# Other PSUM banks for the convolution's shifts and the attention scores, and activation transfers on SyncE's queue

### What does this kernel compute?

```python
xn = _rms_norm(h, norm_w)
p = jnp.einsum('ntd,de->nte', xn, w_in)
q, k, v, z_a, b, c, hc, z_b, g_a, g_b = jnp.split(p, _split_points(), axis=-1)
q = _rope(_rms_norm(q.reshape(n, t, N_HEADS, HEAD_DIM), q_norm_w), pos)
k = _rope(_rms_norm(k.reshape(n, t, N_KV_HEADS, HEAD_DIM), k_norm_w), pos)
...
o_a = attend(q, k, v, sinks)          # window of 128, banded blocks of 128
u = jnp.where(valid[None, :, None], c * hc, 0)
u_ext = jnp.concatenate([conv_prefix.astype(u.dtype), u], axis=1)
o_b = b * _causal_conv(u_ext, conv_w)  # width 3
br_a = jnp.einsum('nte,ed->ntd', o_a * jax.nn.silu(z_a), w_proj_a)
br_b = jnp.einsum('nte,ed->ntd', o_b * jax.nn.silu(z_b), w_proj_b)
mixed = jax.nn.sigmoid(g_a) * br_a + jax.nn.sigmoid(g_b) * br_b
return h + jnp.einsum('ntd,de->nte', mixed, w_out), k, v, u_ext
```

### What does the change do?

The convolution's shift products alternate between the banks `st0`, `st1` and `ob0`, `ob1`, by unit. Attention scores rotate over `st0`, `st1` and the transposes' bank `tp`. The loads of x, the residual loads and the output stores go from GpSimd's to SyncE's queue. A residual load is issued one unit later than before. The transposes of q are deferred by three units of matmuls in place of two.

```diff
--- before.py
+++ after.py
@@ -256,6 +256,7 @@
         ob = [ps("ob%d" % i, [128, 512]) for i in range(3)]
         HB = [(0, 6), (6, 6), (12, 4)]
         tpv = [(tp, tp.t[:])] + [(b_, b_.t[:].bitcast(BF16).rearrange("p a (b c) -> p (a b) c", c=128)) for b_ in stb]
+        stq = [(b_, b_.t[:]) for b_ in stb] + [(tp, tp.t[:].bitcast(F32).rearrange("p (a b) c -> p a (b c)", b=2))]
         st_free = [False]
         cpy = [0]
 
@@ -443,7 +444,7 @@
 
         def stage_x_load(u):
             xb = rot(xbuf, "xbuf")
-            S.dma(lambda e: e.dma_start(out=xb[:], in_=xin[u * 128:(u + 1) * 128, :]), writes=[xb], queue="pool")
+            S.dma(lambda e: e.dma_start(out=xb[:], in_=xin[u * 128:(u + 1) * 128, :]), writes=[xb])
             return xb
 
         def stage_x_p1(u, xb):
@@ -508,6 +509,11 @@
                     S.dma(lambda e, sq_=sq_: e.dma_start(out=ncs_d[sq_, :, hf * 512:(hf + 1) * 512],
                                                          in_=f[sq_ * 8 + 6:sq_ * 8 + 8, :]), reads=[f])
 
+        shsel = {}
+
+        def flat(b_):
+            return b_[:].rearrange("p a b -> p (a b)") if len(b_[:].shape) == 3 else b_[:]
+
         def pre_b(u, hf):
             s = u % G
             ub = BH[hf][s]
@@ -519,20 +525,23 @@
                 prev, prev_ap = ucarry, ucarry[:, hf * 512:(hf + 1) * 512]
             else:
                 prev, prev_ap = BH[hf][s - 1], BH[hf][s - 1][:]
-            sx, sy = stb[0], stb[1]
-            S.op("pe", lambda: T.matmul(sx[:].rearrange("p a b -> p (a b)"), lhsT=shifts[:, m0 + 0, :], rhs=ub[:],
+            par = ctr.get("shpar", 0)
+            ctr["shpar"] = par + 1
+            sx, sy = (stb[0], stb[1]) if par % 2 == 0 else (ob[0], ob[1])
+            shsel[(u, hf)] = (sx, sy)
+            S.op("pe", lambda: T.matmul(flat(sx), lhsT=shifts[:, m0 + 0, :], rhs=ub[:],
                                         start=True, stop=False), reads=[shifts, ub], writes=[sx])
-            S.op("pe", lambda: T.matmul(sx[:].rearrange("p a b -> p (a b)"), lhsT=shifts[:, m0 + 2, :], rhs=prev_ap,
+            S.op("pe", lambda: T.matmul(flat(sx), lhsT=shifts[:, m0 + 2, :], rhs=prev_ap,
                                         start=False, stop=True), reads=[shifts, prev], writes=[sx])
-            S.op("pe", lambda: T.matmul(sy[:].rearrange("p a b -> p (a b)"), lhsT=shifts[:, m0 + 1, :], rhs=ub[:],
+            S.op("pe", lambda: T.matmul(flat(sy), lhsT=shifts[:, m0 + 1, :], rhs=ub[:],
                                         start=True, stop=False), reads=[shifts, ub], writes=[sy])
-            S.op("pe", lambda: T.matmul(sy[:].rearrange("p a b -> p (a b)"), lhsT=shifts[:, m0 + 3, :], rhs=prev_ap,
+            S.op("pe", lambda: T.matmul(flat(sy), lhsT=shifts[:, m0 + 3, :], rhs=prev_ap,
                                         start=False, stop=True), reads=[shifts, prev], writes=[sy])
 
         def ep_b(u, hf, a):
             s = u % G
             f = FH[hf][s]
-            sx, sy = stb[0], stb[1]
+            sx, sy = shsel.pop((u, hf))
             SX, SY = [sx], [sy]
             bev = rot(bevb, "bev")
             S.op("act", lambda: A.copy(out=bev[:], in_=a[:]), reads=[a], writes=[bev])
@@ -540,9 +549,9 @@
             t2 = rot(tB, "tB")
             t3 = rot(tC, "tC")
             cs_ = slice(hf * 512, (hf + 1) * 512)
-            S.op("dve", lambda: V.tensor_tensor(out=t1[:], in0=sx[:].rearrange("p a b -> p (a b)"), in1=wbc[1][:, cs_],
+            S.op("dve", lambda: V.tensor_tensor(out=t1[:], in0=flat(sx), in1=wbc[1][:, cs_],
                                                 op=ALU.mult), reads=SX + [wbc[1]], writes=[t1])
-            S.op("dve", lambda: V.tensor_tensor(out=t2[:], in0=sy[:].rearrange("p a b -> p (a b)"), in1=wbc[0][:, cs_],
+            S.op("dve", lambda: V.tensor_tensor(out=t2[:], in0=flat(sy), in1=wbc[0][:, cs_],
                                                 op=ALU.mult), reads=SY + [wbc[0]], writes=[t2])
             S.op("pool", lambda: P.tensor_tensor(out=t3[:], in0=f[:], in1=wbc[2][:, cs_], op=ALU.mult),
                  reads=[f, wbc[2]], writes=[t3])
@@ -678,21 +687,21 @@
                 if g == 2:
                     need(kb + 1)
                 KT, _, mi = kbd[kb]
-                stt_ = rot(stb, "stb")
+                stt_, stv = rot(stq, "stq")
                 pt = rot(PT, "PT")
                 pts[i] = pt
-                S.op("pe", lambda: T.matmul(stt_[:], lhsT=ident[:],
+                S.op("pe", lambda: T.matmul(stv, lhsT=ident[:],
                                             rhs=masks[:, mi, :].unsqueeze(1).broadcast_to([128, 4, 128]),
                                             start=True, stop=False), reads=[ident, masks], writes=[stt_])
                 for var in range(2):
                     S.op("pe", lambda var=var: T.matmul(
-                        stt_[:, 2 * var:2 * var + 2, :], lhsT=KT[:, g, var, :],
+                        stv[:, 2 * var:2 * var + 2, :], lhsT=KT[:, g, var, :],
                         rhs=QT[:, 2 * g:2 * g + 2, :], start=False, stop=(var == 1)),
                         reads=[KT, QT], writes=[stt_])
                 if "exp" in skip:
                     return
                 S.op("act", lambda: A.activation(out=pt[:].rearrange("p a b -> p (a b)"),
-                                                 in_=stt_[:].rearrange("p a b -> p (a b)"), func=AF.Exp, scale=0.125),
+                                                 in_=stv.rearrange("p a b -> p (a b)"), func=AF.Exp, scale=0.125),
                      reads=[stt_], writes=[pt])
                 pts[i] = pt
 
@@ -793,18 +802,19 @@
 
         wo_buf = {}
         wo_queue = []
+        wo_lagq = []
 
         def wo_load(u, hf):
             xb = rot(xh, "xh")
             wo_buf[(u, hf)] = xb
             S.dma(lambda e: e.dma_start(out=xb[:], in_=xin[u * 128:(u + 1) * 128, hf * 512:(hf + 1) * 512]),
-                  writes=[xb], queue="pool")
+                  writes=[xb])
 
         def ep_wo(u, hf, a):
             xb = wo_buf.pop((u, hf))
             S.op("dve", lambda: V.tensor_tensor(out=xb[:], in0=a[:], in1=xb[:], op=ALU.add), reads=[a, xb], writes=[xb])
             S.dma(lambda e: e.dma_start(out=y_d[(u - 1) * 128:u * 128, hf * 512:(hf + 1) * 512], in_=xb[:]),
-                  reads=[xb], queue="pool")
+                  reads=[xb])
 
         dd = S.new_stream("d2d")
         if "d2d" not in skip:
@@ -898,7 +908,7 @@
                 elif base == "q":
                     ep_q(u, hf, a)
                     if hf == 1:
-                        defer(lambda u=u: q_transposes(u), lag=2)
+                        defer(lambda u=u: q_transposes(u), lag=3)
                 elif name == "kv":
                     ep_kv(u, a)
 
@@ -936,8 +946,10 @@
                         defer(lambda u=u, s=s: half_transposes(u, gbT[s]), lag=2)
                 elif base == "wo":
                     ep_wo(u, hf, a)
+                    if wo_lagq:
+                        wo_load(*wo_lagq.pop(0))
                     if wo_queue:
-                        wo_load(*wo_queue.pop(0))
+                        wo_lagq.append(wo_queue.pop(0))
                 den_ = max(1, n_units_here - 2)
                 tgt = (n_cast * jproc + den_ - 1) // den_
                 while n_emitted < min(tgt, n_cast):
```

### What did one profiled run look like?

One profiled execution on the slowest core, in us unless ns is written; L12 is line 12 of the kernel. 1 busy time (PEld: TensorE's weight loads), 2 busy tenths in 40 slices (PEclk: granted clock), 3 DMA queues, 4 the chain that ended last, 5 costly groups with the idle time before them and its releaser, 6 DMA issues.

```text
span 1447.5 us, 18432 instructions; the slowest of 8 cores (1434.4 to 1447.5 us)
## 1 busy us (share of the span) xinstructions
PE 1004.3 (69%) x5500; PEld 478.2 (33%) x5500; DVE 433.9 (30%) x836; ACT 797.7 (55%) x1260; POOL 436.5 (30%) x476
## 2 busy tenths in 40 slices
PE   0029785667995697866669995596866556579984
PEld 0014332234442242322344442242322333344441
DVE  1001526421341036164212341126355221003331
ACT  0167565578544473745587353383655577775420
POOL 1200565512122117655113222106556110011232
PEclk9999998789998899988789998699989778999997
DMA  6835352202686462422004675553322012116633
GB/s 145 192 122 174 117 175 90 86 13 83 226 276 217 148 202 88 146 75 100 1 30 146 219 239 158 170 182 121 133 93 81 15 51 67 52 45 204 225 124 116
DMA packets 97017, 186.22 MB, mean 129 GB/s; under 512 B 10740, under 2 KB 19060, under 8 KB 96856
## 3 DMA queue, kind: packets, MB, share of 16 engines
q1 hardware_dynamic: 88888, 157.78, 34.7%
q0 software_dynamic: 8032, 27.27, 5.7%
HBM read 175.45 MB, written 13.51 MB: 131 GB/s over the span
## 4 chain that ended last, share of the span: by engine, by line
PE 39%; ACT 16%; DMA 14%; issue 13%; DVE 11%; POOL 5%; SPq 2%; DVEq 1%; ACTq 0%; POOLq 0%
PE p_acc L490 27%; DMA y<-s_xh 8%; PE p_st L684 4%; ACT s_wpc L424 4%; DMA s_stg<-w_in 3%; PE p_st L688 3%; ACT s_PT L694 3%; POOL s_r L607 2%; DVE s_ssq L579 2%; DVE s_qn L584 2%; PE p_ob L721 2%; SPq L360 1%; ACT L694 1%; DVE s_tA L543 1%; DMA s_xbuf<-xin 1%
## 5 line engine op out<-in xcount | busy, mean ns | idle before, releaser
L490 PE MATMUL p_acc<-s_wpc,s_xnT 128*128 128x512 bf16 x2352 | 568.1, 396 | 86.9 <-DVE s_qn L584 44.3
L490 PEld LDWEIGHTS p_acc<-s_wpc,s_xnT 128*128 128x128 bf16 x2352 | 228.0, 100 | 388.6 <-issue 156.0
L424 ACT ACTIVATE s_wpc<-s_stg,s_nw 128x512 bf16<-128x512 f32 x408 | 294.5, 722 | 60.6 <-DMA s_stg<-w_in 36.4
L490 PE MATMUL p_acc<-s_wpc,s_gbT 128*128 128x512 bf16 x544 | 141.1, 415 | 59.8 <-DVE s_xh L805 59.8
L684 PE MATMUL p_st<-s_masks,s_ident 128*128 128x512 bf16 x196 | 91.4, 466 | 97.0 <-ACT s_PT L694 96.8
L694 ACT ACTIVATE s_PT<-p_st 128x512 bf16<-128x512 f32 x196 | 112.7, 597 | 43.9 <-PE p_st L688 41.5
L490 PEld LDWEIGHTS p_acc<-s_wpc,s_gbT 128*128 128x128 bf16 x544 | 54.4, 104 | 134.2 <-issue 85.6
L771 POOL TENSOR_TENSOR s_Ba<-s_Fa,s_tA 128x512 bf16<-128x512 f32 x17 | 21.5, 1271 | 209.0 <-ACT s_tA L770 173.2
L550 POOL TENSOR_TENSOR s_tA<-s_tA,s_qn 128x512 f32<-128x512 f32 x34 | 43.0, 1266 | 128.4 <-DVE s_tA L549 128.4
L440 PE MATMUL p_tp<-s_ident,s_xnb 128*128 128x128 bf16 x72 | 9.2, 308 | 99.1 <-ACT s_xnb L461 99.1
L429 DVE CAST s_wpc<-s_stg 128x1024 bf16<-128x1024 f32 x72 | 60.2, 837 | 42.4 <-PE p_acc L490 36.5
(11 more groups left out here) (140 smaller groups left out, 1446.0 us busy)
## 6 DMA issues: line engine op xcount, KB each, us to landing
s_stg<-w_in SPq DMA_DIRECT2D x102, 1024.0 KB, 6.3
s_stg<-w_pa SPq DMA_DIRECT2D x12, 1024.0 KB, 6.5
s_stg<-w_pb SPq DMA_DIRECT2D x12, 1024.0 KB, 7.0
s_stg<-w_out SPq DMA_DIRECT2D x12, 1024.0 KB, 6.4
s_xbuf<-xin POOLq DMA_DIRECT2D x18, 512.0 KB, 6.2
s_xh<-xin POOLq DMA_DIRECT2D x34, 256.0 KB, 4.3
y<-s_xh POOLq DMA_DIRECT2D x34, 256.0 KB, 3.8
s_xbuf<-cache_k SPq DMA_DIRECT2D x16, 128.0 KB, 2.1
```

Of the source, the lines that this page charges most:

```text
L424: opsl.append(lambda sg=sg, kk=kk, k=k: S.op("act", lambda: A.activation(out=wp[:, k, :], in_=sg[:, kk, :], func=AF.Copy, scale=nw[:, k:k ...
L490: S.op("pe", lambda k=k: T.matmul(a[:], lhsT=lhsT[:, k, :], rhs=wp[:, k, :], start=(k == 0), stop=(k == 7)), reads=[lhsT, wp], writes=[a])
```

### How long did it take before?

| What | Value |
|---|---|
| profiled execution, its own time | 1448.58 us |
| its span (slowest core) | 1447.5 us |
| PE / ACT / POOL / DVE busy | 69% / 55% / 30% / 30% |
| chain that ended last: PE / ACT / DMA / DVE | 39% / 16% / 14% / 11% |
| of it `y<-s_xh` stores | 8% |
| `s_xbuf<-xin` (512 KB), issue to landing | 6.2 us |
| `s_xbuf<-cache_k` (128 KB, SyncE's queue), issue to landing | 2.1 us |
| casts of one weight piece on ACT | 8 x 722 ns |

### Did it help?

Change in run time: -4.0%.

The changed kernel takes 1392.13 us, the median of ten runs (1448.86 us for ten of the kernel before beside it); the ratio is 0.9602, 95% interval 0.9589 to 0.9616. Ratios and intervals here leave runs aside in which the cores of one die had a lower granted clock.

What follows compares the result with a forecast made beforehand. The prediction took the output stage's serial store, reload, next store on GpSimd's in-order queue as the cost to remove. Output -50, start +6, convolution, attention and q lag zero: -44 us, 1405 us, range 1380 to 1428.

Steps and rivals of the forecast that it cites:

- the output term: Output stage: reload no longer ahead of the next store, 3.2 us per unit after 4.55; put at -50 us.
- The x loads on the shared queue: Output stage, passes one and two: weight and x loads in the same stretch take some gain back; no separate size.
- The convolution at zero: Convolution's double buffer: brings nothing, as units follow after 4.19 us, VectorE's in-order chain with GpSimd's 1.27 us addition inside.
- Attention at zero: Third score bank: a few us saved in prompt attention, about as many lost in the cached blocks; zero.
- The start at +6: Kernel start: x loads stand behind a weight half that waits for the first casts; estimated +6 us.
- the other side: Weight and x loads hold up stores and reloads; output stage gains nothing, start still loses; 1456 us, slower 0.07.

### Why was the prediction right, and where its terms were off?

**The main cause.** Ahead of the change, the output stage ran store, reload of the same buffer, next store through one in-order queue; the reload waited for the store's landing, and the next store stood behind it. GpSimd's timeline in the last output stage before shows it:

```profile
1401.83 0.54 POOL L806 DMA_DIRECT2D y<-s_xh  x1
1405.84 0.74 POOL L800 DMA_DIRECT2D s_xh<-xin  x1 [3.46 <-DMA y<-s_xh]
1406.57 0.54 POOL L806 DMA_DIRECT2D y<-s_xh  x1
```

Issuing the reload one unit later, with nothing else changed, took the kernel from 1449 to 1407.5 us (ratio 0.9717); with the move to SyncE's queue as well it took 1392.8 us (ratio 0.9626), as much as the whole change (0.9602). The prediction named this chain, and it held.

**The size of the output term.** It forecast 3.2 us per unit, from a load of 4.3, an addition of 0.7, a store of 3.8 and 0.8 of hand-overs over three buffers, and put the stage at -50 us. Of these it worked out 36, as 27 units of 1.35 us (34 units less the three of each pass whose residual is loaded ahead are 25, so 34 us); the rest stood on the hope that transfers of SyncE's queue might land faster, "up to 60", which it did not work out. That did not come true for the stage as a whole: in the changed kernel the median load took 5.3 us after 4.3, the median store 4.0 after 3.8. The total was still met, 52.8 us for output and what stands behind it, because the prediction took the 4.55 us of the last pass for all three. From the fourth addition of a pass on, averaged over all eight cores, additions stood 6.5 us apart in passes one and two and 4.6 in the last, and after the change 4.5 and 2.7: some 2 us less per unit in every pass, and 25 times 2 is 50. So the mechanism held, and that its size came out at 50 is in part luck. The x loads on the shared queue, which the prediction feared, took some 4 us back: with them alone on GpSimd's queue the two stretches gave 56.6 us. What the queue gave were shorter hand-overs: a reload goes out 0.06 us behind the landing that it waits for in place of 0.54, and issues take 0.33 to 0.39 us in place of 0.54; with the queue moved and the order kept the kernel took 1425.2 us.

**The convolution at zero: right.** The prediction said that VectorE's in-order chain with GpSimd's addition inside sets the pace. TensorE did run ahead, as the chain of waits after shows in the first convolution stage (start us, us, what):

```profile
151.78 1.73 PE p_acc L491 x8
...
154.37 1.73 PE p_acc L491 x8
156.96 1.73 PE p_acc L491 x8
159.55 1.73 PE p_acc L491 x8
```

Its units are 2.6 us apart, and VectorE's timeline of the same stretch keeps its pace:

```profile
155.30 0.69 DVE L560 TENSOR_TENSOR s_Fa<-s_tA,s_bev 128x512 f32<-128x512 f32 x1 [1.52 <-POOL s_tA L559]
155.91 0.69 DVE L552 TENSOR_TENSOR s_tA<-p_ob,s_wbc 128x512 f32<-128x512 f32 x1
156.51 0.68 DVE L554 TENSOR_TENSOR s_qn<-p_ob,s_wbc 128x512 f32<-128x512 f32 x1
157.30 0.69 DVE L558 TENSOR_TENSOR s_tA<-s_tA,s_qn 128x512 f32<-128x512 f32 x1
159.51 0.69 DVE L560 TENSOR_TENSOR s_Fa<-s_tA,s_bev 128x512 f32<-128x512 f32 x1 [1.52 <-POOL s_tA L559]
```

One final multiplication follows the other after 4.21 us (units were 4.19 us apart before), and before each the engine idles 1.52 us for GpSimd. What TensorE gains in the first of these stages it waits for in the stage behind them: 4.2 us shorter, then 3.7 us longer in pass one, and all convolution stages together 207.0 us after 207.4.

**Attention at zero: the mis-sized term.** The prediction set a few us saved in the prompt blocks against as many lost in the cached ones. Measured from before to after, the attention stages became 8.9 us shorter in the two passes with prompt blocks alone and 2.9 longer in the pass that also has the decoding sequences' cached blocks, 6 us in balance (one profiled execution of each kernel). The signs were right and the balance was not: the term put at zero measured -6 us. With the third score bank alone the kernel took 1443.3 us (ratio 0.9944, 0.9923 to 0.9965). TensorE's groups tell what limits it (line, engine, operation, names, shapes, count | busy us, mean ns | idle before us and its releasers), first before, then after:

```profile
L684 PE MATMUL p_st<-s_masks,s_ident 128*128 128x512 bf16 x196 | 91.4, 466 | 97.0 <-ACT s_PT L694 96.8
```

```profile
L693 PE MATMUL p_st<-s_masks,s_ident 128*128 128x512 bf16 x131 | 60.9, 465 | 0.0
...
L693 PE MATMUL p_tp<-s_masks,s_ident 128*128 128x512 bf16 x65 | 31.1, 478 | 70.1 <-ACT s_KT L639 55.2 <-ACT s_xbuf L639 14.9
```

Before, the score matmuls waited 97.0 us in all for the exponentials that free their bank. Now those in the `st` banks wait for nothing, but those in the shared transposes' bank wait 70.1 us, for ScalarE's copies of transposed keys, which use the same bank: most of the wait was traded, not removed.

**The start at +6: right in kind, too large at the start, and not only there.** The first x load now stands behind a weight half that waits for the first casts, as predicted. SyncE's timeline at the start after:

```profile
67.35 0.37 SPq L407 DMA_DIRECT2D s_stg<-w_in  x1
67.81 18.65 SPq L447 DMA_DIRECT2D s_xbuf<-xin  x4
```

ScalarE's timeline there:

```profile
67.69 3.16 ACT L425 ACTIVATE s_wpc<-s_stg,s_nw 128x512 bf16<-128x512 f32 x4 [0.42 <-DMA s_stg<-w_in]
76.61 1.06 ACT L454 ACTIVATE s_xnb<-s_xbuf 128x1024 bf16<-128x1024 f32 x1 [5.76 <-DMA s_xbuf<-xin]
```

It idles 5.76 us for x, where before x lay ready when the casts were done. But the first casts are done sooner, at 67.9 us after 71.1 (all eight cores; 72.4 with the x loads alone put back), since the first weights now land with no x load beside them. The prediction had left this out and kept the weights' landing at 70.6 us. In balance the first stage, `c0`, ended 2.4 us later, and only 0.9 later than with the x loads put back; starts of kernels with x on GpSimd's queue spread from 114.4 to 116.5 us. The prediction took the same cost in later passes only as a part of the output stage's sum. SyncE's timeline at the end of pass one after shows it:

```profile
463.63 0.38 SPq L407 DMA_DIRECT2D s_stg<-w_in  x1
464.10 0.45 SPq L447 DMA_DIRECT2D s_xbuf<-xin  x1
464.65 0.38 SPq L816 DMA_DIRECT2D y<-s_xh  x1
465.12 0.73 SPq L810 DMA_DIRECT2D s_xh<-xin  x1
```

The x load is issued 0.5 us behind a 1 MB weight half, and ScalarE's first use of it starts 8.4 us after its issue, at 472.49. With the x loads alone put back on GpSimd's queue the ratio to the kernel before was 0.9541 (0.9505 to 0.9576), against 0.9602 with them on SyncE's, so this part of the change cost some 9 us by the ratios and 7 by the stages of the two profiled executions. The 6 us forecast for the start alone are near that total by chance: most of the cost fell elsewhere.

**The sum.** -44 us were forecast, 1405 us with a range of 1380 to 1428; -57 us came, 1392 us. The main path was right; the 13 us between them are, by the stages, the attention balance (6 us), a start cheaper by 4 and an output stretch some 3 us better. (The 1456 us named for the other side is one too many: 1449 and 6 are 1455.)

### What carries over to other kernels?

Where loads and stores of the same few buffers share an in-order queue, look at which command waits for a landing and what stands behind it: putting the reload one step later, behind the next store, was worth 41 us here without moving a byte. More PSUM banks brought nothing here where the engine that empties them was itself the pace, and a bank taken from another use brought that use's waits along. Try to leave loads that the next stage waits for off the queue on which large loads go, if another queue is free: it was worth 0.6% here.

### What did the runs show of the hardware that was not expected?

The same 512 KB x loads landed in 6.2 us (median) on GpSimd's queue, in 8.2 us when they shared SyncE's queue with the weights, and in 6.2 us again when they alone were put back; over all kernels with x on GpSimd's queue the median was 5.1 to 6.8 us. The Trainium skill's "DMA: Bandwidth & Descriptors" states in its section "Queues, rings and completion order" that each DMA engine takes turns between the queue rows that have work, packet by packet; by that, a load on a row of its own shares with a weight half in place of standing behind it. The landing times agree with this; no run here looked at the single packets.

Moving the residual transfers to SyncE's queue with their order kept gave 23 us (ratio 0.9839). A reload there was issued 0.06 us behind the store's landing that it waited for, on GpSimd's queue 0.54 us behind it (medians over all cores), and the issues took 0.33 and 0.39 us in place of 0.54 each. Landing to reload, and reload to next store, stood in the serial chain at every step.
